# Compression tokens laid out by position, and the first odd attention pair staged inside the last gate block

### What does this kernel compute?

```python
def compress_blocks(a, idx, pe, w1, w2):          # 31 blocks of 32 tokens, stride 16, 4 groups of 64
    ab = a[:, idx] + pe[None, None, :, None, :]
    ab = ab.transpose(0, 1, 3, 2, 4).reshape(B, nc, NSA_KV_GROUPS, l * HEAD_DIM)
    return jax.nn.silu(ab @ w1) @ w2               # w1: 2048 x 256, w2: 256 x 64
...
    u = h @ w_in
    q, kc, vc, ks, vs, kw, vw, gl, z = jnp.split(u, ODD_SPLITS, axis=-1)
...
    k_cmp = compress_blocks(kc, idx, pe_k, wk1, wk2)
    v_cmp = compress_blocks(vc, idx, pe_v, wv1, wv2)
...  # per query block: o_cmp, o_slc, o_win from three softmax attentions
    return x + (o * jax.nn.silu(z)) @ w_out
```

### What does the change do?

The compression tokens are written with the position outermost and the 128 tokens of a position next to each other, and the stationary operands are taken as contiguous columns. VectorE therefore reads its source with a stride of eight elements where it read contiguously. The second gate block takes its weight rows and activation rows in the order 2, 3, 0, 1. After two of its four chunks ScalarE makes the four high parts of the first odd pair, ahead of its last weight chunk; GpSimd makes their low parts ahead of the low part of the last chunk of the block that follows (`odd_out`). TensorE no longer waits for the whole gate and for the compressed values ahead of the first unit: unit 0 waits for two PSUM banks, unit 1 for four, and the compressed values are waited for ahead of unit 2's place in the loop.

```diff
+LATE_FIRST = (2, 3, 0, 1)
...
-                load_block(CH["odd_z"] + R * i, wo, [(0, 2608 + 512 * i, 512)])
+                load_block(CH["odd_z"] + R * i, wo, [(0, 2608 + 512 * i, 512)], LATE_FIRST if i else range(R))
...
-            split(CH["cmp_k"], 6)
+            split(CH["cmp_k"], 5)
...
+            split(CH["odd_out"], 1, range(R - 1))
             for n in range(4):
                 odd_low(0, n)
+            split(CH["odd_out"], 1, range(R - 1, R))
...
+                if n == 7:
+                    act.wait_ge(chunk_done, R + CH["odd_z"] + R + 2)
+                    for one in range(4):
+                        odd_high(0, one, FOX_UNITS)
             for i in range(2):
                 split_and_take("odd_z", i, O_Z[:, :, 512 * i:512 * i + 512], beside_z, ACT.Silu, "odd")
-            for n in range(4):
-                odd_high(0, n, FOX_UNITS)
             act.wait_ge(sem("cmp_taken"), 2 * NT)
...
-                    v.tensor_tensor(KIN[ab][:, 0:8 * n].rearrange("p (c a) -> p c a", a=8),
-                                    K2[:, i, :, :].rearrange("p g (c a) -> p (g c) a", a=8)[:, ab:P, :],
-                                    PE2[:, i, 8 * ab:8 * ab + 8].unsqueeze(1).to_broadcast((P, n, 8)),
+                    v.tensor_tensor(KIN[ab][:, :].rearrange("p (a c) -> p a c", a=8)[:, :, 0:n],
+                                    K2[:, i, :, :].rearrange("p g (c a) -> p a (g c)", a=8)[:, :, ab:P],
+                                    PE2[:, i, 8 * ab:8 * ab + 8].unsqueeze(2).to_broadcast((P, 8, n)),
                                     ALU.add).then_inc(sem("cmp_in"), 1)
...
-            v.memset(KIN[1][:, 8 * (P - 1):], 0.0)
+            v.memset(KIN[1][:, :].rearrange("p (a c) -> p a c", a=8)[:, :, P - 1:], 0.0)
...
-                            kt = 2 * r + k
+                            kt = 2 * rows[r] + k
...
-                        hi, lo = [part[:, a // 8, a % 8::8] for part in KS]
+                        hi, lo = [part[:, a // 8, P * (a % 8):P * (a % 8) + P] for part in KS]
...
-            block_products(CH["odd_z"] + R, OUT["odd_z"] + 4, True, "odd", between=beside_z1)
-            wait_group(pe, "odd_z")
-            pe.wait_ge(sem("cmp_taken"), 2 * NT)
+            block_products(CH["odd_z"] + R, OUT["odd_z"] + 4, True, "odd", between=beside_z1,
+                           rows=LATE_FIRST)
             for u in range(ODD_UNITS + 3):
...
+                    if u < 2:
+                        pe.wait_ge(bank_free, 4 + OUT["odd_z"] + 4 + 2 * u + 2)
...
+                if u == 2:
+                    pe.wait_ge(sem("cmp_taken"), 2 * NT)
```

More of the change, by code:

```diff
@@ L359, in chunk, with load_block @@
                                      raw_ready[n % R], 32 // len(parts))
-            def load_block(n, mat, parts):
-                for r in range(R):
-                    chunk(n + r, [(at, mat[256 * r:256 * r + 256, a:a + m]) for at, a, m in parts])
+            def load_block(n, mat, parts, rows=range(R)):
+                for at_r, r in enumerate(rows):
+                    chunk(n + at_r, [(at, mat[256 * r:256 * r + 256, a:a + m]) for at, a, m in parts])
             def small(k, mat, a):
@@ L878, in _, with odd_high @@
             cmp_silu(1)
+            def odd_high(i, n, scored):
+                b, src = odd_source(i, n)
+                act.wait_ge(sem("pair_scores"), scored)
+                nc.scalar.activation(O_S[0][:, b, :], src, ACT.Copy).then_inc(sem("odd_high"), 1)
             def beside_z(n):
@@ L1633, in pair_values, with block_products @@
                 last.then_inc(sem("pair_values"), 1)
-            def block_products(n0, o0, tokens, use, outs=4, order=(0, 1, 2, 3), free=None, between=None):
+            def block_products(n0, o0, tokens, use, outs=4, order=(0, 1, 2, 3), free=None, between=None,
+                               rows=range(R)):
                 for r in range(R):
@@ L1639, in block_products @@
                         between(r, 0)
-                    pe.wait_ge(act_low, AT[use] + 2 * r + 2)
+                    pe.wait_ge(act_low, AT[use] + 2 * max(rows[:r + 1]) + 2)
                     pe.wait_ge(split_ready, n0 + r + 1)
@@ L1657, in block_products @@
                                 args = (WH[:, r, k, s], WL[:, r, k, s], ah, al)
-                            last = three(PS[:, j, :], *args, start=kt == 0, stop=kt == NK - 1)
+                            last = three(PS[:, j, :], *args, start=r + k == 0, stop=r + k == R)
                         if r == R - 1 and at < outs - 1:
```

### What did one profiled run look like?

The page is one execution under the profiler, slowest core; times in us unless marked ns, Lnnn a source line. Parts: engine busy times, 40 slices in busy tenths (PEclk is TensorE's granted clock), DMA queues, the critical chain, the costliest instruction groups (busy, mean ns, idle before and its releaser), DMA issues.

```text
span 1585.5 us, 20493 instructions
## 1 busy us (share of the span) xinstructions
PE 1517.2 (96%) x7894; PEld 1223.8 (77%) x7905; DVE 593.4 (37%) x965; ACT 579.8 (37%) x1125; POOL 604.0 (38%) x330
## 2 busy tenths in 40 slices
PE   5999999999999989999999997989899999999999
PEld 4877877888788768888887686667788888888887
DVE  1113114422521234555343578676642332233000
ACT  5112233433223335665342365432234443444110
POOL 3753552554345331332243354400033444444441
PEclk9999999799999999999999999987799999999999
DMA  6543530023234220000122221300012223222331
GB/s 195 109 93 95 125 101 21 1 71 93 67 120 126 88 74 1 2 1 2 36 85 68 67 87 53 120 1 1 1 41 90 89 86 106 93 93 84 102 107 39
DMA packets 77088, 112.28 MB, mean 71 GB/s; under 512 B 8321, under 2 KB 41265, under 8 KB 76881
## 3 DMA queue, kind: packets, MB, share of 16 engines
q1 hardware_dynamic: 74656, 105.82, 22.8%
q0 software_dynamic: 2336, 5.37, 1.2%
q10 hardware_dynamic: 16, 0.00, 0.0%
HBM read 109.06 MB, written 2.10 MB: 70 GB/s over the span
## 4 chain that ended last, share of the span: by engine, by line
PE 74%; issue 12%; POOL 5%; DVE 4%; ACT 2%; DVEq 1%; DMA 1%; another core or an unknown queue 0%; POOLq 0%; SPq 0%; ACTq 0%
PE psum L1588 18%; PE psum L1590 18%; PE psum L1589 17%; PE psum L1631 5%; POOL weight_low L445 4%; PE psum L1599 3%; PE psum L1617 3%; PE psum L1996 2%; PE psum L1567 1%; PE psum L1763 1%; PE psum L1605 1%; PE psum L1709 1%; PE psum L1968 1%; PE psum L1937 1%; PE psum L1602 1%
## 5 line engine op out<-in xcount | busy, mean ns | idle before, releaser
L445 POOL TENSOR_TENSOR weight_low<-weight_raw,weight_high 128x1024 fp32r<-128x1024 f32 x188 | 451.8, 2405 | 612.7 <-ACT weight_high L650 297.4
L1588 PE MATMUL psum<-act_ring,weight_high 128*128 128x512 f32 x704 | 281.0, 399 | 0.1
L1590 PE MATMUL psum<-act_ring,weight_low 128*128 128x512 f32 x704 | 278.7, 396 | 0.0
L1589 PE MATMUL psum<-act_ring,weight_high 128*128 128x512 f32 x704 | 277.7, 394 | 0.0
L650 ACT ACTIVATE weight_high<-weight_raw 128x1024 fp32r<-128x1024 f32 x104 | 110.0, 1060 | 398.4 <-PE psum L1590 393.1
L1588 PE MATMUL psum<-weight_high,act_ring 128*128 128x512 f32 x480 | 194.2, 405 | 2.4 <-DVE odd_k L1222 2.3
L1590 PE MATMUL psum<-weight_high,act_ring 128*128 128x512 f32 x480 | 190.9, 398 | 0.0
L1589 PE MATMUL psum<-weight_low,act_ring 128*128 128x512 f32 x480 | 190.7, 397 | 0.0
L1590 PEld LDWEIGHTS psum<-act_ring,weight_low 128*128 128x128 f32 x704 | 132.6, 188 | 33.1
L1589 PEld LDWEIGHTS psum<-act_ring,weight_high 128*128 128x128 f32 x704 | 132.7, 188 | 31.7
L1588 PEld LDWEIGHTS psum<-act_ring,weight_high 128*128 128x128 f32 x704 | 132.8, 189 | 31.3 <-DVE act_ring L1013 0.4
(11 more groups left out here) (341 smaller groups left out, 2386.7 us busy)
## 6 DMA issues: line engine op xcount, KB each, us to landing
weight_raw<-in_w_ffn_in SPq DMA_DIRECT2D x88, 256.0 KB
weight_raw<-in_even_w_in SPq DMA_DIRECT2D x32, 512.0 KB
weight_raw<-in_w_in SPq DMA_DIRECT2D x24, 512.0 KB
weight_raw<-in_w_ffn_out SPq DMA_DIRECT2D x22, 512.0 KB
weight_raw<-in_odd_w_in SPq DMA_DIRECT2D x20, 512.0 KB
weight_raw<-in_even_w_out SPq DMA_DIRECT2D x8, 512.0 KB
weight_raw<-in_odd_w_in SPq DMA_DIRECT2D x16, 256.0 KB
weight_raw<-in_odd_w_out SPq DMA_DIRECT2D x8, 512.0 KB
```

Source lines behind the costliest of these rows:

```text
L445: nc.gpsimd.tensor_tensor(WL[:, r], RAW[:, r], WH[:, r].bitcast(f32), ALU.subtract).then_inc(split_ready, 1)
L1588: mm(bank, hi_l, hi_r, start=start, stop=False, skip_group_check=True)
L1589: mm(bank, hi_l, lo_r, start=False, stop=False, skip_group_check=True)
L1590: return mm(bank, lo_l, hi_r, start=False, stop=stop, skip_group_check=True)
```

### How fast was the old version?

| what | value |
|---|---|
| time, median of 3 | 1583.73 us (1579.11 to 1613.08) |
| profiled execution, and its span | 1587.36 us, 1585.5 us |
| TensorE busy, mean granted clock | 1517.2 us (96%), 0.968 |
| VectorE, ScalarE, GpSimd busy | 593.4, 579.8, 604.0 us |
| chain that ended last | TensorE 74%, issue 12%, GpSimd 5%, VectorE 4%, ScalarE 2% |
| one high part (ScalarE), one low part (GpSimd) of a weight chunk | 1060 ns, 2405 ns on average |

### What happened to the run time?

Change in run time: -1.1%.

The changed kernel takes 1565.92 us in the median (1560.73 to 1591.42) against 1583.73 us. The ratio is 0.9893 with a 95% interval of 0.9861 to 0.9924, which is 16.9 us less (12.0 to 22.0). Timed again later it came to 0.9908 (0.9872 to 0.9945), 14.6 us less, and a second profile gave the same distances in the changed stage as the first, as had been expected of it. Executions of either kernel fall into fast ones and ones some 2% slower, in which the granted clock is lower outside the changed stage (0.52 for 0.76 from 1060 to 1120 us in the two profiles of the changed kernel), so the ratios are those of the fast ones and single profiles are compared by distances inside the stage.

A forecast was written before the change was run, and what follows sets the result against it. TensorE was taken to bound the kernel in both changed places. Compression 8.3 us plus the start of the pair units 8 us were summed to 16 us, giving 1567 us, between 1559 and 1577 us in 8 cases of 10.

The forecast's parts named there:

- Strided loads held the compression products: Key and value compression: strided stationary loads hold products at 0.238 us; contiguous about 0.125 us, so two blocks can give 10.8 us.
- 2.5 us given back behind the values: After value compression: TensorE waits for the silu behind the last gate chunk's high part, taking back 2.5 us, leaving 8.3 us.
- the risks: Compression: earlier products run into GpSimd's 2.4 us low parts, and new short waits keep the clock low; not separately sized.
- The first unit without a wait for GpSimd: Start of pair units: low parts done before the gate ends, removing 6.27 us idle; unit 2 comes about 6.4 us earlier.
- 1.5 us more from the clock: Start of pair units: some 1.5 us more return if the granted clock, averaging 0.61 before, stays up.
- VectorE's strided reads lie in slack: VectorE's token writes: reading with a stride costs nothing at the end, so no time is counted for it.
- the slower outcome that was named as a rival: VectorE's token writes stretch from 1.2 to several us, delaying PSUM takes; with short waits, about 1588 us; no separate chance.

### Why the prediction held, and which of its terms were off

**Main cause.** The change is 16.9 us faster (ratio 0.9893) for two separate reasons, both on TensorE's path. Contiguous stationary operands bring the stretch from the first compression product to the first product of the values' hidden rows with the second weight from 53.4 to 43.9 us. Staging the first odd pair inside the gate block takes away a TensorE wait of 6.27 us for GpSimd's low part and brings the third attention unit 6.4 us earlier. With the token layout alone the kernel took 1575.69 us (ratio 0.9956) and with the gate part alone, which is the order, the staging and the looser waits, 1575.79 us (0.9955); the two add up to 14.1 us by ratios, inside the interval of the whole, 12.0 to 22.0 us. By distances within one profile, from the first compression product to the third block's decay tree some 430 us behind the change, the token layout alone is 10.0 us ahead, the gate part alone 6.6 us and the whole change 16.9 us.

**Strided loads held the compression products: right.** The forecast held that the stationary loads with a stride of eight f32 set the spacing of the products, 0.238 us, and put 0.125 us for contiguous ones. With the layout changed the loads went from 338 to 188 ns, and the products to one every 0.117 us.

**2.5 us given back behind the values: mis-sized.** The mechanism was right: TensorE, done sooner, now waits for a silu that stands behind the last gate chunk's high part. But it waits 0.84 us. The fetch of that chunk had been put at about 5 us, for which no row was named; it was issued at 496.62 and ScalarE began on it at 500.14, 3.5 us later. A smaller wait, which the forecast named among the risks but not in its sum, came at the end of either compression block: 0.40 and 0.39 us ahead of the first product of the next block. Both end 0.1 us after a low part of GpSimd (470.00 and 498.95), which by then made low parts of 2.4 us each without a pause. The stretch gave 9.5 us for the forecast 8.3.

**The first unit without a wait for GpSimd: right.** The third unit was forecast 6.4 us earlier and came 6.4 us earlier, with no wait at the first unit, 1.01 us at the second for the gate's last tile (forecast 1.3) and 1.16 us at the third for the exponentials. When the high parts were made after the gate's last tile as before, with all else of the change kept, the wait was back at 4.92 us and 5.0 of these 6.4 us were lost. When the old waits were put back but the early staging stayed, 1.4 us were lost.

**1.5 us more from the clock: mis-sized, and not kept.** The forecast added this if the clock stayed up behind the waits. The stretch from the third to the fifth unit fell from 6.3 us at a granted clock of 0.50 (1.2 GHz) to 3.6 us at 1.00 (2.4 GHz), which is 2.7 us. The forecast had read a mean of 0.61 from 585 to 595 us, half of which lies ahead of the first unit; from the first unit to the fifth it was 0.50. But with the gate part alone the clock fell there in both profiles too (0.50 and 0.52), behind the same waits of about 1.0 and 1.2 us. The term came true in the whole change only, and why is open. Little of it lasted: at the fifth unit the whole change is 18.6 us ahead, 2.4 us more than its two parts together (9.7 and 6.5), and at the decay tree 0.3 us more (16.9 for 10.0 and 6.6). The Trainium skill's page "TensorE: Matmul & The Clock Gate", section "HAM oscillation — how this bites in real kernels", tells of waits between bursts of products behind which the clock is low; the trace agrees for the wait of 6.27 us, and with the gate part alone it shows the fall behind the shorter ones too.

**VectorE's strided reads lie in slack: right.** The forecast counted nothing for these reads. The four writes of the tokens each rose by 0.9 to 1.0 us, here the first of them before and then after, in the timeline of VectorE:

```profile
402.53 1.23 DVE L1192 TENSOR_TENSOR cmp_early_in<-cmp_kv_tokens,cmp_pe 128x1024 f32<-128x1024 f32 x1
```

```profile
393.83 2.17 DVE L1196 TENSOR_TENSOR cmp_early_in<-cmp_kv_tokens,cmp_pe 128x1024 f32<-128x1024 f32 x1
```

From the first product of the even layer's output block to the first compression product it is 148.5 us before and 148.4 after, so none of this reached TensorE; the slower outcome that was named as a rival, writes long enough to delay the PSUM takes, did not come. Not foreseen was that VectorE's two low parts of the value tokens took 3.15 and 3.42 us where they had taken 1.23 and 1.22, though they read nothing with a stride. They now ran beside GpSimd's unbroken low parts, and did so with the token layout alone too (3.09 and 3.42 us); no run shows the cause apart. They ended at 481.5 us, 11 us ahead of the first product that needs them.

**Not foreseen: 1.7 us given back later.** At the fifth unit the changed kernel is 18.6 us ahead (9.5 and 9.1); at the decay tree 430 us on it is 16.9 us ahead. Of the difference 1.4 us lie from the odd layer's first index score on: to the tree it is 175.9 us for 174.5, and the granted clock over the first 55 us of that is 0.94 in place of 0.97. With either part alone it is 174.2 and 174.3 us, so the loss comes only with the two together; its cause is open. The forecast total, 16 us, was near 16.9 partly by luck, because the misses point both ways: 1.2 us more from the compression, 1.1 us more from the units, 1.7 us less later.

### What carries over to other kernels?

Here products whose spacing did not fall with their columns were held by their stationary loads. Where you see such a spacing, see whether that operand is strided, and move the stride to an engine with slack, as here to VectorE, whose writes grew by 0.9 us at no cost to the end. Where an engine waits at the border of two stages for a chain of small conversions, see which buffer keeps them from starting earlier, and take first what frees that buffer. Ahead of trusting a gain, look for the next thing that is tied to the same weight stream: here a silu behind a chunk's arrival took 0.84 us back.

### What did the runs show that was not expected?

The granted clock behind a short wait went with the kernel here, for a reason that stays open: behind waits of 1.01 and 1.16 us it stayed at 1.00 in both profiles of the whole change and fell to 0.50 and 0.52 in the two of the gate part alone, a difference of 2.6 us at the fifth unit (65.7 for 68.3 us). And two engines took longer in like measure with a stride of eight f32: TensorE's loads of 128 columns 338 for 188 ns, VectorE's sum of 1024 elements 2.17 for 1.23 us. In VectorE's sum the second operand is also repeated along the innermost axis in place of an outer one, and no run tells that from the stride.
